# Packed sums of squares in front of the later sub-layers, and the first shift and scale made tile by tile

## The diff under test

Four parts.

1. In front of sub-layers 1 to 5, the squares of x go to eight slots of their own in `sq8` (in the place of `xl`, the half that is not in use) and no longer wait for PE. PE adds four tiles at once: matmuls by `ones[:, 0:32]` into the four groups of 32 output partitions, twice for each half (`quad`), ACT copies the 128 partial rows (`quad_copy`), and one matmul by `ones` adds these (`quad_total`, four tenths of a unit later). The factor 32 is in the scale of the Ln.
2. In sub-layer 0, shift and scale come by feature tile from one weight `wfirst` (both for 128 features, 1 MB each): PE multiplies by the condition in four column groups (`first_sums`), ACT copies (`first_copy`), PE turns and adds the four groups (`first_turn`), DVE makes the factors (`first_factors`). Both halves are normed in one go, and three units of both halves run interleaved by k tile; sums are three tiles ahead and turns two. The first phase has role "M": no F0 and F1 units. x is loaded by feature tiles and its squares are made on ACT and DVE. Mod tiles of the later sub-layers start with unit 4.
3. At the end ACT scales half 1 by the gate (`end_factor`), so that DVE multiplies two tiles by rb at once, and loads the Ln table ahead of the last square.
4. Half 1 of y is written in four pieces, each as soon as its two tiles are updated.

```diff
-        return [Phase("guA", s, 2 * HALF[0], KD, "F", "wgu", 2 * FFT * f),
+        return [Phase("guA", s, 2 * HALF[0], KD, "F" if s else "M", "wgu", 2 * FFT * f),
...
-        if not u.place[0] and u.p.name in ("guA", "guB", "dnA"):
+        if not u.place[0] and u.p.name in ("guA", "guB", "dnA") and u.u > FIRST:
...
-        PRE_DIRECT = {0: {(2, 9): (0, 1), (3, 1): (2,), (3, 3): (3,), (3, 5): (4,), (3, 7): (5,), (3, 9): (6, 7)},
-                      1: {(3, 4): (0, 1), (4, 4): (2, 3), (5, 4): (4, 5), (6, 0): (6, 7)}}
+        PRE_QUAD = {0: {(3, 1): 0, (3, 9): 1}, 1: {(4, 4): 0, (6, 0): 1}}
+        PRE_TOTAL = {0: (4, 3), 1: (6, 4)}
... SP
+            sp.dma_start(cond_cols[:, :], d["cond_cols"]).then_inc(cols_in, 16)
             sp.dma_start(cond_rows[0:1, :], d["cond_rows"]).then_inc(rows_in, 16)
+            load_x(0)
+            load_x(1)
+            load_unit(units[0])
+            load_unit(units[1])
+            load_first(0)
             for dst, src in ((bmod[:, :, :], d["bmod"]), ...
+            load_first(1)
+            load_first(2)
+            load_unit(units[2])
+            for k in range(3, KD):
+                load_first(k)
...
+            for k in range(0, KD, 2):
+                sp.wait_ge(x_ready[1], KD * last_sub + k + 2)
+                sp.dma_start(d["y"][:, k:k + 2, C:T], x[:, k:k + 2, C:T]).then_inc(out_sem, 16)
... ACT
                 if kind == PRE and s:
                     act.wait_ge(x_ready[h], KD * (s - 1) + k + 1)
+                    nc.scalar.square(pre_slot(h, k), half(x[:, k, :], h)).then_inc(sq_done[h], 1)
+                    return
...
+            def quad_copy(s, h):
+                act.wait_ge(quad_sum[h], s)
+                nc.scalar.copy(sq_slot(h, 1), norm_total(PRE, s, h)).then_inc(quad_cp[h], 1)
...
             high(units[0])
             high(units[1])
+            first_root()
+            first_copy(1)
+            high(units[2])
+            first_shifted(0)
+            first_copy(2)
+            for k in range(1, KD):
+                first_shifted(k)
+                if k + 2 < KD:
+                    first_copy(k + 2)
...
+            act.wait_ge(lg_done[1], norm_no(POST, last_sub))
+            act.wait_ge(log_in, 1)
+            nc.scalar.activation(tick[:, 0:1], eps[:, 0:1], ACT.Ln)
             post_square(last_sub, 1, units[-1], KD - 1)
+            end_factor(KD - 1)
             root(POST, last_sub, 1)
... DVE
+            first_factors(0)
+            first_normed(0)
+            first_factors(1)
+            first_normed(1)
+            first_lows(0)
+            low(units[2])
+            for k in range(1, KD):
+                first_lows(k)
+                if k + 1 < KD:
+                    first_factors(k + 1)
+                    first_normed(k + 1)
... PE
+            def quad(s, h, g):
+                pe.wait_ge(sq_done[h], squares_before(PRE, s) + 4 * g + 4)
+                for q in range(4):
+                    ins = nc.tensor.matmul(norm_total(PRE, s, h)[32 * q:32 * q + 32, :], ones[:, 0:32], pre_slot(h, 4 * g + q),
+                                           start=(g == 0), stop=(g == 1))
...
+                for k in range(KD):
+                    for h in range(2):
+                        pe.wait_ge(xn_ready[h], k + 1)
+                    first_products(us[0], k)
+                    if k + 2 < KD:
+                        first_turn(k + 2)
+                    first_products(us[1], k)
+                    if k + 3 < KD:
+                        first_sums(k + 3)
+                    if k:
+                        first_products(us[-1], k - 1)
+                first_products(us[-1], KD - 1)
...
+            def first_sums(k):
+                pe.wait_ge(first_in[k], 16)
...
+                for j in range(KD):
+                    r = 32 * (j % 4)
+                    ins = mm(P[r:r + 32, 6 + k % 2, 0:256], cond_cols[:, 32 * j:32 * j + 32], first_weights(k)[:, j, :],
+                             start=(j < 4), stop=(j >= 4))
```

More of the change, by code:

```diff
@@ L29 @@
 FIRST_MODS = 16
+FIRST = 3
 AREA = 95744
@@ L1027, in _ @@
                     nc.scalar.activation(sc[c][:, 512 * q:512 * q + 512], P[:, 2 * c + q, :], ACT.Silu).then_inc(silu_c, 1)
[L1028 to L1036, removed]
+                for k in (4 * c, 4 * c + 2):
+                    act.wait_ge(x_in[c], 16)
+                    nc.scalar.square(ft[:, k, :], x[:, k, :]).then_inc(x_even, 1)
             high(units[0])
-            for q in range(2):
-                act.wait_ge(scale_sum, 1)
-                nc.scalar.copy(scale_rows[0:2, 512 * q:512 * q + 512], P[0:2, 4 + q, :]).then_inc(scale_cp, 1)
             high(units[1])
[L1042 to L1045, removed]
+            first_root()
[7 more added lines that the diff above has]
+                    first_copy(k + 2)
             for u in units:
                 p, s = u.p, u.p.s
-                if 2 < u.u + 2 < len(units):
-                    high(units[u.u + 2])
+                if u.u != 1 and u.u + 2 < len(units):
+                    high(units[u.u + 2 if u.u else FIRST])
                 where, i = u.place
@@ L1057, in _ @@
                     window0(s, i, (p.name, s))
-                if where == "F0" and not s and i in FIRST_NORMED:
-                    shifted(0, 1, FIRST_NORMED[i])
+                    if s == last_sub and i:
+                        end_factor(i - 1)
                 if where == "F0" and s:
@@ L1503, in with_bias, with first_lows @@
+            def first_lows(k):
+                for h in range(2):
+                    dve.wait_ge(xh_done[h], k + 1)
+                for c, t0, t1 in WHOLE:
+                    V.scalar_tensor_tensor(xl[:, k, t0:t1], ft[:, k, t0:t1], mod[:, k, c:c + 1],
+                                           xh[:, k, t0:t1].bitcast(F32), ALU.add, ALU.subtract).then_inc(xn_ready[c], 1)
             def with_bias(lo, n):
@@ L1527, in post_factor @@
                                        ALU.mult, ALU.mult).then_inc(fac_ready, 1)
-            pre_factor(0)
-            for k in range(KD):
-                normed(0, 0, k)
-                if k:
-                    lows(0, 0, k - 1)
-                if k == KD - 2:
-                    low(units[2])
-            lows(0, 0, KD - 1)
+            first_factors(0)
[9 more added lines that the diff above has]
+                    first_normed(k + 1)
             for u in units:
@@ L1547, in _ @@
                     window1(s, i)
-                if where == "F0" and not s and i in FIRST_NORMED:
-                    normed(0, 1, FIRST_NORMED[i])
-                    if FIRST_NORMED[i]:
-                        lows(0, 1, FIRST_NORMED[i] - 1)
                 if where == "F1" and i == 0:
-                    if s:
-                        lows(s, 1, KD - 2)
+                    lows(s, 1, KD - 2)
                     lows(s, 1, KD - 1)
@@ L1660, in window0 @@
                 if s < last_sub:
-                    for k in PRE_DIRECT[0].get(place, ()):
-                        total(PRE, s + 1, 0, k)
+                    if place in PRE_QUAD[0]:
+                        quad(s + 1, 0, PRE_QUAD[0][place])
+                    if place == PRE_TOTAL[0]:
+                        quad_total(s + 1, 0)
             def window1(s, place):
```

256 lines of the change are left out of this document (157 added, 99 removed).

## The computation

```python
sh1, sc1, g1, sh2, sc2, g2, sh3, sc3, g3 = jnp.split(mod[:, None, :], N_MOD, axis=-1)   # mod = silu(cond) @ w_mod + b_mod
hf = rmsnorm(x, norm_pre[l, 0]) * (1 + sc1) + sh1
x = x + 0.5 * g1 * rmsnorm(swiglu(hf, w_gate, w_up, w_down), norm_post[l, 0])
hm = rmsnorm(x, norm_pre[l, 1]) * (1 + sc2) + sh2
x = x + g2 * rmsnorm(mixer(hm), norm_post[l, 1])          # s = 1: attention, s = 4: Mamba-2 scan
hf = rmsnorm(x, norm_pre[l, 2]) * (1 + sc3) + sh3
x = x + 0.5 * g3 * rmsnorm(swiglu(hf, ...), norm_post[l, 2])
# rmsnorm(x, g) = x * rsqrt(mean(x * x over the 1024 features) + eps) * g
```

## The kernel as it stood

| | before |
|---|---|
| median of 3 runs | 2952.91 us (2951.89 to 2957.1) |
| the profiled execution | 2948.93 us |
| its span | 2947.1 us |
| granted TensorE clock, mean | 0.991 |
| PE busy | 2852.2 us, 97% |
| DVE busy | 1753.6 us, 60% |
| ACT busy | 1105.6 us, 38% |
| POOL busy | 254.8 us, 9% |
| DMA | 350.33 MB, mean 119 GB/s |
| matmuls of the large products (L1686) | 4016 + 1408 of each of the three kinds in the trace, three kinds |

### One profiled run, no edit

One profiled execution on the slowest core, in us unless ns is written; L12 is line 12 of the kernel. 1 busy time (PEld: TensorE's weight loads), 2 busy tenths in 40 slices (PEclk: granted clock), 3 DMA queues, 4 the chain that ended last, 5 costly groups with the idle time before them and its releaser, 6 DMA issues.

```text
span 2947.1 us, 47180 instructions
## 1 busy us (share of the span) xinstructions
PE 2852.2 (97%) x19366; PEld 2699.6 (92%) x19366; DVE 1753.6 (60%) x2640; ACT 1105.6 (38%) x1750; POOL 254.8 (9%) x201
## 2 busy tenths in 40 slices
PE   8999999998799999999999999999979999999997
PEld 5999999986599999999999999999945799999997
DVE  6566666647766656657564646467768747432334
ACT  5311126446965111246211126653324446211123
POOL 0000002000020000010000002000048511000002
PEclk9999999999999999999999999999989999999999
DMA  6545444420044444443544433622211133322233
GB/s 228 165 145 190 145 147 138 154 72 32 23 136 150 146 141 131 157 144 120 165 148 131 144 114 128 183 92 73 74 66 33 58 103 126 109 86 66 76 104 115
DMA packets 106968, 350.33 MB, mean 119 GB/s; under 512 B 11137, under 2 KB 29825, under 8 KB 106497
## 3 DMA queue, kind: packets, MB, share of 16 engines
q1 hardware_dynamic: 101122, 338.27, 35.7%
q10 hardware_dynamic: 5632, 9.05, 0.9%
HBM read 336.66 MB, written 10.62 MB: 118 GB/s over the span
## 4 chain that ended last, share of the span: by engine, by line
PE 85%; DVE 6%; ACT 3%; issue 3%; POOL 2%; DMA 0%; ACTq 0%; SPq 0%; DVEq 0%
PE P L1686 80%; PE P L1637 2%; ACT pb L884 1%; POOL mraw L687 1%; PE P L1745 1%; POOL toff L691 1%; DVE toff L1466 1%; DVE xs L1431 1%; DVE wl L1123 1%; DVE st L1257 1%; DVE xl L1163 0%; PE P L1889 0%; ACT pb L893 0%; PE P L2011 0%; DVE ft L1155 0%
## 5 line engine op out<-in xcount | busy, mean ns | idle before, releaser
L1686 PE MATMUL P<-xh,wh 128*128 128x320 f32 x4016 | 1017.4, 312 | 7.3 <-DVE xl L1163 6.4
L1686 PE MATMUL P<-xh,wl 128*128 128x320 f32 x4016 | 1004.3, 309 | 0.0
L1686 PE MATMUL P<-xl,wh 128*128 128x320 f32 x4016 | 1004.1, 309 | 0.0
L770 ACT CAST wh<-raw 128x1024 fp32r<-128x1024 f32 (+1 forms) x431 | 481.9, 1119 | 965.8 <-PE P L1686 809.7
L1123 DVE TENSOR_TENSOR wl<-raw,wh 128x1024 fp32r<-128x1024 f32 (+1 forms) x431 | 565.0, 1311 | 292.1 <-ACT wh L770 291.7
L1686 PEld LDWEIGHTS P<-xh,wh 128*128 128x128 f32 x4016 | 695.3, 188 | 16.1 <-issue 6.9
L1686 PEld LDWEIGHTS P<-xl,wh 128*128 128x128 f32 x4016 | 694.9, 188 | 2.5
L1686 PEld LDWEIGHTS P<-xh,wl 128*128 128x128 f32 x4016 | 694.6, 188 | 0.0
L1686 PE MATMUL P<-hh,wh 128*128 128x320 f32 x1408 | 382.2, 312 | 0.0
L1686 PE MATMUL P<-hl,wh 128*128 128x320 f32 x1408 | 377.0, 308 | 0.0
L1686 PE MATMUL P<-hh,wl 128*128 128x320 f32 x1408 | 377.0, 308 | 0.0
(11 more groups left out here) (240 smaller groups left out, 2423.1 us busy)
## 6 DMA issues: line engine op xcount, KB each, us to landing
raw<-wgu_d SPq DMA_DIRECT2D x216, 512.0 KB, 3.7
mraw<-wmod_d SPq DMA_DIRECT2D x128, 512.0 KB, 3.6
raw<-wdB_d SPq DMA_DIRECT2D x64, 704.0 KB, 4.1
raw<-wdA_d SPq DMA_DIRECT2D x32, 704.0 KB, 5.3
raw<-ain_d SPq DMA_DIRECT2D x28, 512.0 KB, 3.5
raw<-sz_d SPq DMA_DIRECT2D x26, 512.0 KB, 3.8
raw<-sx_d SPq DMA_DIRECT2D x24, 512.0 KB, 3.5
raw<-aout_d SPq DMA_DIRECT2D x16, 512.0 KB, 3.6
```

Of the source, the lines that this page charges most:

```text
L770: nc.scalar.copy(wh[:, u.u % SPLITS, 0:n], raw[:, u.u % 2, 0:n]).then_inc(hi_done, 1)
L1686: ins = nc.tensor.matmul(P[:, u.banks[i], 0:C], w[:, u.u % SPLITS, k * 128:(k + 1) * 128], m[:, k, C * h:C * h + C], start=(k == 0 and w i ...
```

## Expected

PE, busy 97% of the span, was taken as the bound; squares 5.1, start 6.3 and end 3.9 sum to 15.3 us, taken from the median 2952.9 to give 2937.6 us, range 2923 to 2948.

## Timing with the edit

The edit hardly moved the run time (-0.48%).

The kernel after takes 2936.03 us (median of 6 runs, 2934.38 to 2940.27), the kernel before in the same comparison 2952.4 us (6 runs): 16.4 us less by the medians. The ratio is 0.9952, 95% interval 0.9941 to 0.9963, which is 14.2 us (10.9 to 17.4). Forecast were 15.3 us and 2937.6 us.

The account below looks back on a forecast made before the run.

Parts of the forecast that it names:

- the three sums: Savings forecast by part: packed squares 5.1 us, new start 6.3 us, end (parts 3 and 4) 3.9 us.
- A quad of 0.96 us: Packed squares on PE: 0.535 us running four at a time, plus 0.43 us lost going in and out.
- rival D: Packed matmuls of 320 columns do not overlap as those of 128: -13 us and more, near 2955 us; chance 0.03.
- 3.0 us for half 1: Squares, half 1: saving left after longer F1 waits, 2 us for s = 2 to 5 and 1.0 for s = 1.
- 2.7 us for half 0 behind the feed-forward blocks, the POST square 0.95 us late: Three half 0 places: the last POST square misses PE by about 0.95 us, leaving 3 x 0.9 us saved.
- Half 0 after attention and scan, -0.3 each, with 4 us of wait in place of 2.65: Two half 0 places: PE's wait at 879.08 swallows the whole saving; Ln 0.3 us later, lost twice.
- The first large product at 28.2 us: Start: unit 2's weights at 25 us, their `high`, first shift and lows put the first large product at 28.2 us.
- 3 us of lost clock, 6.8 us low: Start: PE nearly idle from 18 to 28 us, so about 6.8 us at clock 0.50, booked as 3 us.
- Unit 3 held up by 0.5 us: Start: the evacuation of the first units holds up unit 3 by 0.5 us.
- The end, 3.9 us: Parts 3 and 4: Ln table 0.4, DVE period 0.75, output in quarters 2.7 us; bounds 2.5 and 4.6.
- Two bounds: Squares: 13 us lost if four went one by one; start: 13 us saved with full clock and half the edges.
- rival C: PE stays at 1.2 GHz through the whole interleaved phase, decided from 37 us low: 2960.8 us; chance 0.05.

Follow-up runs that it names:

- fill: Kernel after with nine sums of 320 columns that nobody reads in PE's gaps between 17 and 27 us; ratio 0.9938, 18.3 us less than before.

## Afterwards

### Why the prediction held, and where its steps missed

The time, 2937.6 us against 2936.0, and the three sums (5.1, 6.3, 3.9 against 4.7, 6.8, 5.6 alone) are within what the runs can tell. Below them the steps are less exact. That the squares came out near 5.1 is in part luck: of its three terms half 1 was put 2.4 us too high, half 0 behind the feed-forward blocks 2.0 too low, half 0 behind attention and scan 0.8 too high.

- **A quad of 0.96 us**: 0.87. The packing of 320 columns runs four at a time, rival D is out. The edges are 0.33 us instead of 0.43.
- **3.0 us for half 1**: 0.6 by the traces (0.75, -0.35, 0.1, 0.3, -0.25 for s = 1 to 5). The wait grew as worked out, by 1.25 us against 1.3, and PE gained 2.0 us a half. But the step took the wait for its whole price. It brought half clock in 9 of 21 places, 3 us a run, and no term had that. At s = 1 the new wait of 0.9 was 1.0 to 1.6.
- **2.7 us for half 0 behind the feed-forward blocks, the POST square 0.95 us late**: 4.7 us. The square was 0.26, 0.1 and 0.26 us late in the trace of after, and 0.04 to 1.65 in the five, 0.43 on average: the term was twice too large.
- **Half 0 after attention and scan, -0.3 each, with 4 us of wait in place of 2.65**: -0.75 and -0.6. Behind the waits for the two quads (1.42 and 1.22 us above) 0.8 us of PE's 2.0 were left, and the wait of 2.65 did not grow, but these 0.8 went too. PE of the kernel after, and the stretch:

```profile
870.01 0.38 PE L1806 MATMUL P<-xh,wh 128*128 128x320 f32 x1 [0.72 <-issue]
...
874.68 2.47 PE L1724 MATMUL P<-nbuf,ones 128*128 128x320 f32 x4 [2.68 <-POOL nbuf L687]
876.49 0.94 PE L1806 MATMUL P<-xh,wh 128*128 128x320 f32 x1
...
874.60:878.00 3.40, 3.31 (x8) 2.56 (x9) 2.14 (x5) 2.45 (x5) 0.00 (x0) 0.50 0.54 176
```

  2.68 us of idle against 2.65, but 0.72 more ahead of it, and the four sums and what follows run at half clock. Of the four traces with old squares three do so too, so how much of this loss is the quads' and how much chance can't be told.
- **The first large product at 28.2 us**: 26.3 to 27.7. What holds it was named rightly (unit 2's weights); their landing was booked 0.5 to 2 us late.
- **3 us of lost clock, 6.8 us low**: 10.2 to 17.0 us low, 2.8 us of cost by fill. The duration was taken far too short, the cost not, since some of the low time fell before the first large product.
- **Unit 3 held up by 0.5 us**: 1.57 us of idle. The table load ahead of sg was overlooked in the new place.
- **The end, 3.9 us**: 4.2 in every trace.
- **Two bounds** do not come out of their own terms: four squares one by one would lose 14 us, not 13, and full clock with half the edges would give the start some 11, not 13. Neither enters the sum.

Against rival C: from 38.4 us at the latest the interleaved phase ran at full clock; 1.2 GHz lasted 17 us at most, where that rival needs 37.

### What to carry to other kernels

When packing makes a reduction cheap but adds a hop, count the hop at the reader and take it back elsewhere: here quads and sums that stand two or three k tiles earlier in PE's list were worth 8 us, more than the packing itself (4.7). Price a wait of the bounding engine not by its length alone but by what the clock does after it, and judge that from several traces, since the one trace of before showed none of it. An early phase with idle holes can be paid back by work that nobody reads.

### What was not expected of the hardware

- PE's granted clock fell from 2.4 to 1.2 GHz behind waits of about 2 us (1.82 of idle in the row) in 9 of 21 places, behind those of 1.0 to 1.6 at s = 1 in none of 5, and behind those of 0.7 (0.57) in none of 27; each time for 3.4 us, with PE busy throughout in the stretch shown.
- At the start, idle times of 0.6, 0.3, 0.5, 0.2 and 2.5 us between small matmuls went with 17.0 us at 1.2 GHz; with these holes filled but for one idle of 0.89 us there were none, at about the same DMA share (0.87 and 0.88).
- Two executions of one kernel differed by 30 us of low clock (75 and 44), and their spans by 9 us.
